# One branch's gates projected in the second stage, and rotary's swapped half moved between partitions by DMA

## The diff under test

The DeltaNet branch's gates leave the first stage. In the second stage a lane of the lowest rank projects them in quarters (two matmuls a unit); VectorE copies the raw logits from PSUM and they are stored; in the third stage ScalarE applies bias and tanh to them after the load. The second stage's other projections go in quarters too. Rotary's product with the swapped weights goes: VectorE multiplies the one product by cosine and by the signed sine, four DMAs move the second to the partner partitions, 32 at a time, and VectorE adds. In the stick-breaking steps the carry's matmuls become a unit of their own that can go before the triangular ones, once the scores are read, and the running sum waits for the carry unit and no longer for the triangular one. A rank function puts the memory and retention lanes ahead of the attention's on ties while their share of work done is behind that of the 160 steps. Tables, ring buffers and weight blocks are adapted.

```diff
-            key = (s, e[0])
+            key = (s, rank(e[0]))
...
     def fill_jobs(l):
...
-            yield "z", blk, ("w_in", l, C_SBZ + blk * 128 if blk < 4 else C_RTZ + (blk - 4) * 128, 128)
-        for dc in range(8):
-            yield "g", dc, ("w_in", l, C_G + KEPT * D + dc * 128, 128)
+            yield blk, ("w_in", l, C_SBZ + blk * 128 if blk < 4 else C_RTZ + (blk - 4) * 128, 128)
     def fill_lane(D):
-        for what, i, src in fill_jobs(D["l"]):
+        for i, src in fill_jobs(D["l"]):
...
-                D["fill"].append((what, i, tc, p))
+                D["fill"].append((i, tc, p))
...
     def fill_ev_lane(D):
...
-        for _ in range(64):
+        for _ in range(32):
...
-            what, i, tc, p = D["fill"][0]
+            i, tc, p = D["fill"][0]
...
-            u = P.unit("f_ev", l=D["l"], what=what, i=i, tc=tc, n=n, p=p, free=free)
+            u = P.unit("f_ev", i=i, tc=tc, n=n, p=p, free=free)
...
-            P.est("act", 0.6 if what == "z" else 0.69, [p["mm"], free], u["t"], "silu")
-            v = P.unit("f_st", what=what, i=i, tc=tc, n=n, t=u["t"])
+            P.est("act", 0.6, [p["mm"], free], u["t"], "silu")
+            v = P.unit("f_st", i=i, tc=tc, n=n, t=u["t"])
...
     def s_phase(l):
...
-        X = dict(l=l, qkv={}, over={}, steps=[], z=[], ln=[], run={}, tri={}, w={}, av={}, ob=[], ms=[], q=[], f=[], zfree={}, rope={}, rv={}, kd={}, qc={}, scm={},
-                 kv={}, Sb={}, o={}, norms=[], robs=[], free={}, mq={}, mem=None, pn=[], pt={}, st=None)
-        weave(P, [sb_w_lane(X), sb_z_lane(X), sb_tri_lane(X), sb_e_lane(X), sb_run_lane(X), sb_av_lane(X), sb_ob_lane(X),
-                  ev_lane(X, X["q"]), sb_proj_lane(X), m_lane(X), m_tr_lane(X), ev_lane(X, X["f"]), r_proj_lane(X), r_lane(X), r_rob_lane(X), r_norm_lane(X)])
+        X = dict(l=l, qkv={}, over={}, steps=[], z=[], ln=[], run={}, tri={}, cy={}, w={}, av={}, ob=[], ms=[], q=[], f=[], sg=[], ropes=[], zfree={}, rope={}, rv={}, kd={}, qc={}, scm={},
+                 kv={}, Sb={}, o={}, made=0, norms=[], robs=[], free={}, mq={}, mem=None, pn=[], pt={}, st=None)
+        lanes = [sb_w_lane(X), sb_z_lane(X), sb_tri_lane(X), sb_cy_lane(X), sb_e_lane(X), sb_run_lane(X), sb_av_lane(X), sb_ob_lane(X),
+                  ev_lane(X, X["q"]), sb_proj_lane(X), m_lane(X), m_tr_lane(X), r_add_lane(X), ev_lane(X, X["f"]), r_proj_lane(X), r_lane(X), r_rob_lane(X), r_norm_lane(X), sg_ev_lane(X), sg_lane(X)]
+        total = 1.75 * 40 + 1.6 * 16 + 1.5 * 16 + 0.8 * 16
+        def rank(k):
+            if k < len(lanes) - 10 or k >= len(lanes) - 2:
+                return k
+            made = 1.75 * X["made"] + 1.6 * len(X["pn"]) + 1.5 * len(X["norms"]) + 0.8 * len(X["robs"])
+            return k - 100 if made / total < len(X["w"]) / 160 / 1.0 else k
+        weave(P, lanes, rank)
...
+    def sg_lane(X):
+        for dc in range(8):
+            w = None
+            for tc in range(NT):
+                while len(X["sg"]) >= 1:
+                    yield lambda: len(X["sg"]) < 1
+                yield ("pe", [], 1)
+                w = w or P.weight(("w_in", X["l"], C_G + KEPT * D + dc * 128, 128))
+                p = product()
+                for q in range(4):
+                    if q:
+                        yield ("pe", [], 0)
+                    P.unit("pq", ws=[w], w=w, tc=tc, q=q, p=p)
+                    P.est("pe", 0.45, [p["free"]], p["mm"] if q == 3 else None)
+                w["done"] = p["mm"]
+                X["sg"].append((dc, tc, p))
+            P.over(w)
+    def sg_ev_lane(X):
+        st = {}
+        for n in range(32):
+            while not X["sg"]:
+                yield lambda: X["sg"]
+            dc, tc, p = X["sg"][0]
+            free = st.get(n - 2)
+            yield ("dve", [p["mm"], free], 0)
+            X["sg"].pop(0)
+            u = P.unit("sg_ev", n=n, p=p, free=free)
+            u["t"] = read(p)
+            P.est("dve", 0.69, [p["mm"], free], u["t"])
+            v = P.unit("sg_st", i=dc, tc=tc, n=n, t=u["t"])
+            v["st"] = st[n] = (f"g_st{n % 2}", P.t(f"g_st{n % 2}", 16))
+            P.at[v["st"]] = P.at[u["t"]] + 4.0
+        P.gates = [st[30], st[31]]
     def sb_order():
...
     def sb_tri_lane(X):
...
-            while len(X["ln"]) <= n or (n and not X["steps"][n][1]["first"] and n - 1 not in X["run"]):
-                yield lambda: len(X["ln"]) > n and (n == 0 or X["steps"][n][1]["first"] or n - 1 in X["run"])
+            while len(X["ln"]) <= n or (n and not X["steps"][n][1]["first"] and n not in X["cy"]):
+                yield lambda: len(X["ln"]) > n and (n == 0 or X["steps"][n][1]["first"] or n in X["cy"])
...
-            u["carry"] = None if k["first"] else X["run"][n - 1]
-            u["c1"] = None if k["first"] else X["steps"][n - 1][1]["c0"]
-            yield ("pe", [u["ln"], u["carry"]], 0)
+            yield ("pe", [u["ln"]], 0)
...
-            P.est("pe", 0.08 + (512 - k["c0"]) / 512 * (0.43 if k["first"] else 0.86), [u["ln"], u["carry"]], u["tri"])
+            P.est("pe", 0.08 + (512 - k["c0"]) / 512 * 0.45, [u["ln"]], u["tri"])
+    def sb_cy_lane(X):
+        for n in range(160):
+            while len(X["steps"]) <= n or "e" not in X["steps"][n][2] or (n and not X["steps"][n][1]["first"] and n - 1 not in X["run"]):
+                yield lambda: len(X["steps"]) > n and "e" in X["steps"][n][2] and (n == 0 or X["steps"][n][1]["first"] or n - 1 in X["run"])
+            _, k, u = X["steps"][n]
+            if k["first"]:
+                continue
+            u["carry"] = X["run"][n - 1]
+            u["c1"] = X["steps"][n - 1][1]["c0"]
+            yield ("pe", [u["e"], u["carry"]], 0)
+            u["cy"] = X["cy"][n] = ("sb_cy", P.t("sb_cy"))
+            P.unit("sb_cy", u=u)
+            P.est("pe", 0.08 + (512 - u["c1"]) / 512 * 0.45, [u["e"], u["carry"]], u["cy"])
     def sb_run_lane(X):
...
-            while n not in X["tri"]:
-                yield lambda: n in X["tri"]
+            while len(X["ln"]) <= n or not (X["steps"][n][1]["first"] or n in X["cy"]):
+                yield lambda: len(X["ln"]) > n and (X["steps"][n][1]["first"] or n in X["cy"])
...
+                while n not in X["tri"]:
+                    yield lambda: n in X["tri"]
...
-            toks = [u["ln"], None if k["first"] else u["tri"]]
+            toks = [u["ln"], None if k["first"] else u["cy"]]
...
-    def half_products(kind, X, w, tc, out):
-        p = product()
-        for half in range(2):
-            if half:
+    def quarter_products(kind, X, w, tc, out, reads=1):
+        p = product(reads)
+        for q in range(4):
+            if q:
...
-            P.unit(kind, ws=[w], w=w, tc=tc, half=half, p=p)
-            P.est("pe", 0.88, [p["free"]], p["mm"] if half else None)
+            P.unit(kind, ws=[w], w=w, tc=tc, q=q, p=p)
+            P.est("pe", 0.45, [p["free"]], p["mm"] if q == 3 else None)
...
+        X["made"] += out is not X.get("sb_out")
...
     def sb_proj_lane(X):
...
-            us = 2.3 if kind == "r_rope" else 0.69
-            yield ("dve", [p[-1]["mm"], kw.get("free")], 0)
+            while kind == "r_rope" and X["ropes"] and "add" not in X["ropes"][-1]:
+                yield lambda: "add" in X["ropes"][-1]
+            free = X["ropes"][-1]["add"] if kind == "r_rope" and X["ropes"] else None
+            yield ("dve", [p[-1]["mm"], kw.get("free") if kind != "r_rope" else free], 0)
...
-                u["ta_prev"] = X["free"].get("ta")
-                u["ta"], u["tk"] = read(p[0]), read(p[1])
-                u["t"] = X["free"]["ta"] = sv()
-            else:
-                u["t"] = read(p[0])
-            P.est("dve", us, [p[-1]["mm"], kw.get("free")], u["t"])
+                u["ta_prev"] = free
+                u["ta"], u["t"] = read(p[0]), read(p[0])
+                P.est("dve", 0.69, [p[-1]["mm"], free], u["ta"])
+                P.est("dve", 0.69, [p[-1]["mm"]], u["t"])
+                d = P.unit("r_sw", after=u["t"])
+                u["sw"] = d["sw"] = ("r_sw", P.t("r_sw", 64))
+                P.at[u["sw"]] = P.at[u["t"]] + 2.8
+                X["ropes"].append(u)
+                continue
+            u["t"] = read(p[0])
+            P.est("dve", 0.69, [p[-1]["mm"], kw.get("free")], u["t"])
...
-            elif kind == "r_rope":
-                X["rope"][kw["hp"], kw["which"], kw["tc"]] = u["t"]
...
+    def r_add_lane(X):
+        for n in range(16):
+            while len(X["ropes"]) <= n:
+                yield lambda: len(X["ropes"]) > n
+            r = X["ropes"][n]
+            yield ("dve", [r["sw"], r["free"]], 0)
+            u = P.unit("r_add", r=r)
+            r["add"] = X["rope"][r["hp"], r["which"], r["tc"]] = u["t"] = sv()
+            P.est("dve", 0.69, [r["sw"], r["free"]], u["t"])
     def m_lane(X):
...
-                ws = None
+                w = None
...
-                    yield ("pe", [], 2)
```

(142 more changed lines are left out.)

6 lines of the change are left out of this document (1 added, 5 removed).

## The computation

```python
h = rmsnorm(x, norm_g[l])
proj = jnp.einsum('bsd,de->bse', h, w_in[l])          # 9992 columns, 4 x 1024 of them gate logits
...
after = lax.cumsum(log_stay, axis=3, reverse=True) - log_stay        # stick-breaking attention
w = jnp.where(causal, jnp.exp(jax.nn.log_sigmoid(z) + after), 0.0)
...
def rope(x, positions):                                # retention's q and k, head size 64, half 32
    x1, x2 = xf[..., :half], xf[..., half:]
    return jnp.concatenate([x1 * cos - x2 * sin, x1 * sin + x2 * cos], axis=-1)
...
gates = jax.nn.sigmoid(gate_logits + b_gate[l]).reshape(b, s_len, N_BRANCH, D_MODEL)
merged = (gates[:, :, 0] * (o_sb @ w_br_sb[l]) + gates[:, :, 1] * (o_dn @ w_br_dn[l])
          + gates[:, :, 2] * (o_rt @ w_br_ret[l]) + gates[:, :, 3] * (o_mem @ w_br_mem[l]))
x = x + merged @ w_out[l]
```

## Baseline

| | |
|---|---|
| runs | 2904.17, 2903.3, 2926.62 us (median 2904.17) |
| profiled execution | 2902.5 us; span of the slowest core 2900.9 us, of all cores 2878.7 to 2900.9 us |
| granted TensorE clock, by core | 0.923 to 0.930 |
| busy: PE, VectorE, ScalarE, GpSimd | 86%, 56%, 60%, 17% of the span |
| chain that ended last | PE 58%, VectorE 13%, issue 9%, ScalarE 9%, DMA 8% |
| stores of kept gates (gs<-s_fst) | 64 issues of 256 KB, 4.1 us from issue to landing |
| loads of silu gates (s_fst<-zs) | 64 issues of 128 KB, 2.2 us from issue to landing |

### Its profile

The page is one execution under the profiler, slowest core; times in us unless marked ns, Lnnn a source line. Parts: engine busy times, 40 slices in busy tenths (PEclk is TensorE's granted clock), DMA queues, the critical chain, the costliest instruction groups (busy, mean ns, idle before and its releaser), DMA issues.

```text
span 2900.9 us, 56915 instructions; the slowest of 8 cores (2878.7 to 2900.9 us)
## 1 busy us (share of the span) xinstructions
PE 2501.6 (86%) x18960; PEld 1199.8 (41%) x18960; DVE 1633.7 (56%) x2583; ACT 1745.2 (60%) x2589; POOL 500.2 (17%) x781
## 2 busy tenths in 40 slices
PE   2887889798898976999978889898889978689997
PEld 0344444353344432444433444444343534234443
DVE  4789981146544442655568898603655444345555
ACT  3756664388878795222346667536988788922223
POOL 1535332000000000111025344300001000011100
PEclk8989999998999996999988789999999999789998
DMA  5733215710110003433366231264101100054424
GB/s 144 110 48 53 40 30 113 145 25 18 17 32 9 17 12 87 82 75 73 102 161 95 38 56 27 51 162 73 19 12 27 29 15 11 15 125 76 80 62 174
DMA packets 116175, 184.41 MB, mean 64 GB/s; under 512 B 14528, under 2 KB 41408, under 8 KB 115904
## 3 DMA queue, kind: packets, MB, share of 16 engines
q0 software_dynamic: 52656, 82.50, 19.3%
q1 hardware_dynamic: 63248, 98.27, 11.2%
HBM read 220.22 MB, written 42.34 MB: 91 GB/s over the span
## 4 chain that ended last, share of the span: by engine, by line
PE 58%; DVE 13%; issue 9%; ACT 9%; DMA 8%; POOL 1%; DVEq 1%; SPq 0%; ACTq 0%; POOLq 0%
PE ps L2557 19%; PE ps L2758 7%; PE ps L2567 4%; PE ps L2579 4%; PE ps L2600 4%; PE ps L2605 3%; DMA gs<-s_fst 3%; DVE s_dacc L2028 3%; PE ps L2587 3%; PE ps L2614 2%; PE ps L2767 2%; PE ps L2369 2%; ACT s_spb L1883 1%; ACT s_pe L1911 1%; ACT s_wv L1890 1%
## 5 line engine op out<-in xcount | busy, mean ns | idle before, releaser
L2557 PE MATMUL ps<-s_hT,s_wb 128*128 128x512 bf16 x2688 | 643.9, 381 | 8.6 <-ACTq L1586 6.4
L2557 PEld LDWEIGHTS ps<-s_hT,s_wb 128*128 128x128 bf16 x2688 | 254.0, 98 | 319.3 <-issue 35.2
L1967 ACT ACTIVATE s_sg<-ps,s_bgh 128x512 f32<-128x512 f32 x192 | 132.0, 687 | 417.7 <-PE ps L2557 415.0
L2175 DVE TENSOR_TENSOR s_run<-s_run,s_spb 128x1024 bf16<-128x1024 bf16 (+3 forms) x288 | 173.8, 603 | 331.1 <-PE ps L2605 247.8
L1890 ACT ACTIVATE s_wv<-ps 128x1024 bf16<-128x1024 f32 (+2 forms) x320 | 285.6, 895 | 101.9 <-PE ps L2605 95.8
L1876 ACT ACTIVATE s_ez<-ps 128x1024 f32<-128x1024 f32 (+2 forms) x320 | 285.5, 892 | 51.2 <-PE ps L2591 37.1
L1883 ACT ACTIVATE s_spb<-s_ez 128x1024 bf16<-128x1024 f32 (+2 forms) x320 | 297.3, 929 | 7.0
L1664 POOL DMA_DIRECT2D s_wb<-w_in x252 | 138.1, 550 | 785.2 <-PE ps L2557 305.4
L2369 PE MATMUL ps<-s_hT,s_wb 128*128 128x512 bf16 x1024 | 249.9, 397 | 23.9 <-DMA s_wb<-w_in 9.9
L2028 DVE SCALAR_TENSOR_TENSOR s_dacc<-s_dxin,s_dncw,s_dacc 128x512 f32<-128x512 f32 x288 | 238.1, 838 | 25.7 <-ACT s_dacc L1788 14.5
L2567 PE MATMUL ps<-s_hT,s_wb 128*128 128x512 bf16 x1024 | 244.8, 391 | 1.8 <-ACT s_dnrs L1869 1.7
(11 more groups left out here) (261 smaller groups left out, 3837.0 us busy)
## 6 DMA issues: line engine op xcount, KB each, us to landing
s_wb<-w_in POOLq DMA_DIRECT2D x252, 256.0 KB, 4.6
gs<-s_fst SPq DMA_DIRECT2D x64, 256.0 KB, 4.1
s_kg<-gs SPq DMA_DIRECT2D x64, 256.0 KB, 6.4
s_xt<-xT SPq DMA_DIRECT2D x4, 2048.0 KB, 12.8
s_oRT<-xT SPq DMA_DIRECT2D x4, 2048.0 KB, 9.2
zs<-s_fst SPq DMA_DIRECT2D x64, 128.0 KB, 2.2
s_fst<-zs SPq DMA_DIRECT2D x64, 128.0 KB, 2.2
s_wout<-w_out POOLq DMA_DIRECT2D x16, 256.0 KB, 6.5
```

Source lines behind the costliest of these rows:

```text
L2557: i = pe.matmul(ps[b][:, :], lhsT=wb(w)[:, k, :], rhs=hT[:, k, tsl(u)], start=(k == 0), stop=(k == 7))
```

## Forecast, written ahead of the run

TensorE alone bounds the first stage's end; in the second, the interlock of attention's chain and filler sets the length, neither engine filling it. 2904 - 109 + 0 + 4 = 2799 us, put at 2805 for imperfect filler placement; range 2765 to 2850.

## Timing with the edit

Change in run time: -3.3%.

The changed kernel is faster: 0.9673 of the time of the kernel before (95% interval 0.9596 to 0.9751), by the two executions at 2813.46 and 2816.61 us. Run again on another chip it gave 0.9709 (0.9689 to 0.9729), 2815.56 to 2819.55 us. The forecast was 2805 us, 2765 to 2850. Some executions of every kernel here had the cores of one die, or of both, at a lower granted clock, and are left out of all comparisons (two of this kernel's four, at 2902.9 and 3075.97 us).

A forecast was written before the change was run, and what follows sets the result against it.

The forecast's parts named there:

- The first stage: End of each first stage, TensorE alone setting the pace: 256 gate matmuls leave, 54.7 us a layer, 109 us for two.
- TensorE's added work in the second stage: Second stage: gates add 54.7 us a layer, swapped-weight matmuls leave (-27.4), so TensorE has 27 us more to do.
- The second stage as an even trade: Second stage: freer carry and quarters taken as even with extra TensorE work, 0 us, 20 either way in each layer.
- What the step lumped together: Second stage: carry's matmuls (83.3 us busy a layer), quarters, 32 VectorE evictions of about 0.69 us, 16 DMA round trips.
- the share of the DMA queues (0.10): Second stage: the 16 round trips through DMA go in queues otherwise busy for 0.10 of the time.
- The third stage: Third stage: 32 tanh of about 0.7 us go to ScalarE; first gates load and pass it before the merge, +2 us a layer.
- The strongest way to end slower: Second stage: retention held back, its chain running alone after attention; 55 us of gates plus some 10 us rotary each, 2925 us.

## Looking back

### Why the prediction was right, and where a step of it missed

The main cause of the outcome is the move of 32 gate products a layer out of a stretch in which TensorE worked alone into a stage in which it had idle time. The first stages fell from 480.9 and 478.6 us to 425.4 and 423.9; the second grew only from 576.8 and 573.2 to 588.5 and 588.0. The move put alone on the kernel before gave 2850 us of 2907 (0.9804, interval 0.978 to 0.9827), 57 us; everything but the move gave 2887 us in one execution, 20 us; together they gave about 92. The 20 us hide a larger gain: with only the carry's matmuls put back in line the kernel took 2861 us against 2818 on the same chip, so that part is worth some 42 us, and the others together took about half of it away.

- The first stage: right. The prediction took 256 matmuls at 0.214 us each, 54.7 us a layer, from stretches where TensorE was at 45.6 to 50 of 50 us and VectorE at 0 to 1.5. Measured: 55.5 and 54.7 us. The work taken from this stretch came back whole.
- TensorE's added work in the second stage: right. It said 27 us, 256 matmuls in and 128 out; between the first and the last exp of the scores TensorE's busy time rose from 484.1 to 508.8 us.
- The second stage as an even trade, 0 us with 20 either way: the step that missed, though within its band. It grew by 11.7 and 14.8 us, which is 26 of the 110 us that the first stages gave.
- What the step lumped together was large on both sides, and none of it had been sized; that the terms cancelled to within the band was in part luck. The carry's matmuls, taken out of the chain softplus, triangular sum, carry, exp, are worth 25 to 26 us a layer: with them put back in line the second stages were 614.5 and 612.6 us against 589.6 and 587.0 on the same chip, the kernel 0.9845 (0.9821 to 0.987) against 0.9709 (0.9689 to 0.9729). All of the change beside the gates' move took 18 us off each second stage, which stood at 606.2 us with the gates moved alone, so what is left beside the carry (rotary by DMA, projections planned two matmuls a unit, ranks that let lanes that are behind go first) cost more than it brought: with the carry back in line the second stages were 8 and 6 us longer than with the gates moved alone, though measured on another chip.
- The loss that a run names is the wait for the DMA of the swapped half, by where the plan put the add. The prediction looked at the share of the DMA queues (0.10) and at VectorE's extra work, and not at when the half arrives and what stands behind the add. Four DMAs are issued one after another at some 0.57 us each and the landing takes 2.0 us, 4.3 us at these medians; in the first layer the first seven adds began 3.9 to 6.2 us after their multiply, where the plan had counted on 2.8. VectorE runs in fixed order: it stood idle for 38.7 us before the adds of the first layer's second stage. In the one such wait that was read closely, a running sum that stood behind the add began 3.9 us after its softplus had ended, and in that stretch ScalarE fell to 32 of 50 us. With this one estimate set to 6.0 us, and the same work in another order, the wait fell to 4.2 us, the second stages to 575.9 and 573.7 us, and the kernel to 0.9604 (0.9582 to 0.9627), about 23 us below the change. These stages are as long as before the change (576.8 and 573.2 us): the even trade that was forecast is there once the add is placed by the arrival that was measured.
- What rotary by DMA is worth. Dropping 128 matmuls (27.4 us of TensorE work) a layer gave 6 to 7 us with the adds set too early: with the swapped weights put back the second stages were 594.1 and 594.8 us, the kernel 2830 us. Against the well placed adds it is 18 to 21 us a layer. So rotary by DMA gained even as placed, and the loss beside the carry has another source too: in that kernel, with no DMA to wait for but with the carry, the products in quarters and the ranks of the change, the second stages were only 11 to 12 us shorter than the 606.2 of the gates moved alone, while the carry by itself is worth 25 to 26. If the parts add up, quarters and ranks cost some 13 us a layer; this is an estimate from differences between kernels and chips, and no run shows it directly.
- The third stage, forecast +2 us a layer for the load and tanh of the first gates: measured -0.4 and -2.4 us from its first to its last merge matmul. The gates' tanh took 22.3 us of ScalarE, which is busy for 100 of the 310 us from 1100 to 1410 us.
- The strongest way to end slower, the gates' 55 us and serial rotary steps exposed in the second stage, did not come: even the move alone made each second stage only 29 to 33 us longer.

The Trainium skill, "DMA: Bandwidth & Descriptors", section "Anatomy of one DMA", gives about 2.0 us of fixed time to a DMA whatever its size; it states it for DMAs issued from GpSimd. The trace agrees for these, issued from SyncE: 64 KB land in 1.9 us at least and 2.0 at the median. The same page's "Rules for kernel authors" say to issue the DMA early and to wait on its semaphore late; the estimate of 6.0 us did the second of these, and each second stage was 13 to 14 us shorter.

Left open: quarter products and the rank function were not run apart, so the 13 us estimated for them isn't shown and how it divides isn't known; nor do the runs tell how much of the gain from the estimate of 6.0 us is the shorter wait itself and how much the new order around it. Near the end of the attention, from 995 to 1075 us, TensorE is busy for 56.65 of 80 us and ScalarE for 74.82, as in such a stretch before the change (56.55 and 73.59), and no run tried to fill TensorE's gaps there. That everything but the move gives 20 us rests on one execution, and its stage times on four cores of another.

### What to carry to other kernels

Price a move of filler by the stretch it leaves and the stretch it enters: out of a stretch where one engine works alone it gives its full duration (55 of 54.7 us), and where engines wait for each other it takes about half of it (31 of 54.7). An operation that waits for a DMA costs an in-order engine not its own 0.7 us but all that stands ready behind it: in a plan made ahead, enter the DMA's time as issue times the number of issues plus landing, read from a trace (here 4.3 us at the medians, and up to 6.2 measured), and put other work before the wait. In a chain that hands a sum from step to step, do first the part that depends on the last step alone, so that only the new part stays between the engines (25 us a layer here).

### What the runs showed of the hardware

DMAs of 64 KB from one part of SBUF to another, each from and to 32 partitions, took 0.51 us at least and 0.57 to 0.59 us at the median on the issuing queue, one after another, and 1.9 to 4.3 us (median 2.0) on the slowest core of the changed kernel, at most 6.3 on any core of the kernels traced, from issue to landing. The first stage's stretch, where TensorE worked alone, gave back 52.3 to 56.5 us a layer in every kernel without the gates there, for 54.7 us of matmuls.
